# Three instructions moved at a unit's end: the copy of a product, a sum behind the banks' sums, and the forget gate's powers

## The chip, the cores and the metric

One core of a Trainium2 chip runs the whole program. The metric is device time in microseconds (us) of one execution; the kernel before takes 2236.22 us, the median of three runs.

## The reference

Two layers on 512 tokens of width 2048: a gated MLP with chunked position mixing (A), then attention with a forget gate (B). Nearly all the work is in four matrix products of fp32 data.

```python
def spatial_gating_layer(x, norm_g, w_in, v_norm_g, w_s, b_s, w_out):
    h = rms_norm(x, norm_g)
    u, v, z = jnp.split(h @ w_in, 3, axis=-1)          # w_in: 2048 x 12288
    u = jax.nn.gelu(u)
    v = rms_norm(jax.nn.gelu(v), v_norm_g)
    ...
    y = u * mixed * jax.nn.silu(z)
    return y @ w_out                                   # w_out: 4096 x 2048

def forgetting_attention_layer(x, norm_g, w_in, f_bias, q_norm_g, k_norm_g, w_out):
    h = rms_norm(x, norm_g)
    proj = h @ w_in                                    # w_in: 2048 x (4 * 2048 + 16)
    q, k, v, z, f_logit = jnp.split(
        proj, [B_WIDTH, 2 * B_WIDTH, 3 * B_WIDTH, 4 * B_WIDTH], axis=-1)
    ...
    log_f = jax.nn.log_sigmoid((f_logit + f_bias).astype(jnp.float32))
    cum = jnp.cumsum(log_f, axis=1).transpose(0, 2, 1)
    ...
    logits = logits + c_blk[..., :, None] - cum[:, :, None, :]
    ...
    y = out * jax.nn.silu(z)
    return y @ w_out                                   # w_out: 2048 x 2048
```

## The kernel before

**Units and steps.** The big products are cut into 22 units (0 to 21). Units 0 to 3 make v of layer A, 4 to 11 its u and z, 12 and 13 a part of its output projection; after these the rest of that projection is done tile by tile; units 14 to 21 make layer B's q, k, v and z (14, 16, 18 and 21 a q and k, the others a v and z). A unit makes 1024 output columns for all 512 tokens with seven block products instead of eight (a Strassen-like scheme): sums of blocks of the weights are multiplied with sums of blocks of the tokens, which lie ready in `x1h/x1l` and `x2h/x2l`. A unit has 16 steps along the contraction: eight of the first half (`ph` 0, four products each, called pP, pX, pR and pY after the PSUM tiles of two banks into which they accumulate) and eight of the second half (`ph` 1, three products: pP, pX, pY). A step is written here as (unit, half, k), so (2, 0, 1) is the second step of unit 2.

**Split numbers.** Each fp32 factor is split into a high and a low part, and a product is done as high x high, high x low, low x high: TensorE's lines L1417, L1418, L1419, two token tiles each, six matmuls to a product.

**The work for one step.** SyncE loads the weight blocks into `raw` (four blocks of 512 columns; four buffers, in parts of layer B three). VectorE adds blocks in place (`sums`, L1857, or L1859 in a second half), ScalarE copies to the high part `u_hi` in two pieces (`high`: the first piece at L905, the second at L910), VectorE subtracts to make the low part `u_lo`, also in two pieces (`low_first` L1882, `low_other` L1889). TensorE's pP and pX of a step need the first piece (`lo1_first`), pR and pY the second (`lo1_ready`). In the first half VectorE also makes a sum of three blocks, `sum_t2` (L1871, one step ahead); ScalarE issues the DMA that stores it (`store_t2`, L893, which waits for that sum and stands in its queue between the two pieces of a step) and the second half reads it back.

**The unit's end.** pP of step (u, 1, 7) finishes the unit's pP (`m6_done`). ScalarE's `end_leave` copies it to SBUF (`eU`, L1000). VectorE's `sums_end` makes three results in a row: `cA = eU + pX` (L1983), `e57 = -e57 - eU` (L1985), `eU = -eU - pY` (L1991). TensorE's first step of the next unit writes to the same banks again: its pP waits for `eU_ready`, its pX for `c21_ready` (that is `cA`), its pY for `c12_ready` (that is the last of the three). The order of its products is pP, pX, pR, pY; in units 1 and 15, which follow a unit whose last product ends later, it is pP, pX, pY, pR, and there pR waits for one more sum of VectorE (`sum_11`, L1972). After units 5 to 12 TensorE transposes a tile between the last step and the next unit (L1558). Each engine's queue is in the order of the code; nothing reorders it.

**The forget gate.** In unit 16 (b is 2) TensorE makes the forget logits, VectorE moves them out (`forget_leave`, L2278 to L2284) and ScalarE takes powers (`forget_exp`: Abs at L1268, Exp at L1270). In unit 17 (b is 3) ScalarE takes the logarithm (`forget_log`, L1274) and VectorE the running sum along the tokens (`forget_sums`, L2289 to L2293), which GpSimd stores. In the first half of unit 17 ScalarE also squares q and k (`qk_square`, L1220, steps 1 to 4) and VectorE sums the squares (`qk_sum`, L2229, steps 2 to 5).

Of the kernel before, what the change touches and what calls it, by code (L numbers as in the profile page):

```python
# [35 lines left out]
def build_trunk(nc, x, a_norm_g, a_w_in, a_v_norm_g, a_w_s, a_b_s, a_w_out,  # L36
                b_norm_g, b_w_in, b_f_bias, b_q_norm_g, b_k_norm_g, b_w_out, out):
    SEQ, D = x.shape[1], x.shape[2]
    NT = SEQ // P
# [27 lines left out]
    UB = NS  # L67
# [34 lines left out]
    with ExitStack() as ctx:  # L102
# [779 lines left out]
        def _(act):  # L882
# [7 lines left out]
            def store_t2(u, k):  # L890
                q = u * KP + k
                act.wait_ge(t2_ready, q + 1)
                act.dma_start(t2_dram[k, :, :], t2[:, q % 2, :]).then_inc(t2_stored[q % 2], 16)  # L893

            def high(u, ph, k):
                g = step_of(u, ph, k)
                hi, m = u_hi[:, u_of(g), :, :], raw_of(g)
                act.wait_ge(t_ready, g + 1)
                if g == STEPS:
                    act.wait_ge(step_done, STEPS)  # L900
                elif g == STEPS + 1:
                    act.wait_ge(tile_used, B0)
                elif g >= 2:
                    act.wait_ge(first_done, g - 1)
                act.activation(first_tiles(hi), first_tiles(m), ACT.Copy).then_inc(hi1_first, 1)  # L905
                if ph == 0 and not first(u):
                    store_t2(u, k)
                if g >= 2 and not STEPS <= g < STEPS + 2:
                    act.wait_ge(step_done, g - 1)
                act.activation(other_tiles(hi, u, ph), other_tiles(m, u, ph), ACT.Copy).then_inc(hi1_ready, 1)  # L910
# [56 lines left out]
            def middle_leave(u):  # L967
# [19 lines left out]
                act.activation(p1[:, :, :], pP, ACT.Copy).then_inc(e1_ready, 1)  # L987
                act.wait_ge(first_done, step_of(u, 0, KP - 1) + 1)
                act.activation(p57[:, :, :], pX, ACT.Copy).then_inc(e7_ready, 1)

            def end_leave(u):

                act.wait_ge(m6_done, u + 1)
                if u == 0:
                    act.wait_ge(sq_ready, KP * NT)
                if u > UB:
                    act.wait_ge(qkT_psum, turns_before(u + 1))
                    if stores_before(u + 1):
                        act.wait_ge(vz_stored, 16 * stores_before(u + 1))
                act.activation(eU[:, :, :], pP, ACT.Copy).then_inc(eU_ready, 1)  # L1000

            def v_gate(i, b):

# [100 lines left out]
            for u in range(1, NS):  # L1104
                for ph in range(2):
                    for k in range(KP):
                        high(u, ph, k)
                        if ph == 0:
                            if k == 0:
                                end_leave(u - 1)  # L1110
                                if u > VU + 1:
                                    y_leave(u - VU - 2, 1)
                            elif u <= VU:
                                if k <= 4:
                                    v_gate(u - 1, k - 1)
                            elif u <= NU and (k == 2 or k == 3):
                                z_gate(u - VU - 1, k - 2)
                        else:
                            if k == 0:
                                middle_leave(u)  # L1120
                            if u <= VU:
                                if k == 5:
                                    act.wait_ge(ws_psum, u)
                                    act.activation(ws_raw[:, :, :], pR[:, 0, :].rearrange("p (g t) -> p g t", g=4),
                                                   ACT.Copy).then_inc(ws_T_ready, 1)
                            elif u <= NU and (k == 1 or k == 2):
                                v_scale(u - VU - 1, k - 1)
                            elif u <= NU and k == 7:
                                y_leave(u - VU - 1, 0)
                            if u == NS - 1 and k >= 2:  # L1130
                                y_high(k - 2)
# [179 lines left out]
            for u in range(UB + 1, NUT):  # L1311
                b = u - UB
                turns = KIND[b] == "vz" and KIND[b - 1] == "qk"
                for ph in range(2):
                    for k in range(KP):
                        high(u, ph, k)
                        if ph == 0:
                            if k == 0:
                                end_leave(u - 1)
                                if u - 1 > UB and KIND[b - 2] == "qk" and KIND[b - 1] == "vz":  # L1320
                                    qk_turned(turns_before(u) - 1)
                            elif KIND[b - 1] == "vz":
# [6 lines left out]
                                        wf_high(n)  # L1329
                            elif k <= 4:  # L1330
                                if b == 3 and k == 1:
                                    forget_log()
                                qk_square(turns_before(u) // 4, u - 1, QK_ORDER[k - 1])
                        else:
# [3 lines left out]
                                qk_turned(turns_before(u) + k - 5)  # L1338
                            if b == 2 and k == 1:
                                wf_high(3)  # L1340
                            if b == 2 and k == KP - 1:
                                forget_exp()
                            if u == NUT - 1:
                                if k == 1:
                                    exps(0)
# [504 lines left out]
        def _(dve):  # L1850
# [233 lines left out]
            for u in range(1, NS):  # L2084
                for k in range(KP):
# [5 lines left out]
                        sums(u, 1, 0)  # L2091
                    if k == 0:
                        low(u, 0, 0)
                        sum_t2(u, 1)
                        sums_end(u - 1)
                        if u == 1:
                            sum_11(0)
                        low(u, 0, 1)
                    elif k > 1:
                        low_other(u, 0, k)  # L2100
# [249 lines left out]
            for u in range(UB + 1, NUT):  # L2350
# [3 lines left out]
                for k in range(KP):  # L2354
# [5 lines left out]
                        sums(u, 1, 0)  # L2360
                    if k == 0:
                        low(u, 0, 0)
                        sum_t2(u, 1)
                        sums_end(u - 1)
                        if u == UB + 1:
                            sum_11(UB)
                        low(u, 0, 1)
# [11 lines left out]
                            qk_norm(n, u - 1, QK_ORDER[1])  # L2379
                    elif KIND[b - 1] == "vz" and 4 <= k <= 5:  # L2380
                        z_half(u - 1, k - 4)
                    if b == 3 and k == 1:
                        forget_sums()
                for k in range(KP):
                    low_first(u, 1, k)
# [124 lines left out]
```

## Time and profile before

| | us |
|---|---|
| median of three runs (2235.53 to 2237.31) | 2236.22 |
| the profiled execution, its own time | 2239.52 |
| its span, first to last instruction | 2237.7 |
| TensorE busy, share of the span | 2211.4 (99%) |
| VectorE busy | 1713.6 (77%) |
| ScalarE busy | 1156.4 (52%) |

The granted clock of TensorE is 1.000 over the span. Busy shares of TensorE are by modelled ends: matmuls overlap, so a row of 0.39 us is followed by the next a little over 0.2 us later, and the time between starts is what a matmul costs. A row of the timeline gives start, length, engine, line, operation, output and input, and in brackets the idle time ahead of it on its engine with the work that ended the wait.

### The profile page before, as it was taken

The numbers are of one execution on the slowest core, as the hardware profiler recorded it, in microseconds if no ns is written. First come the engines' busy times: TensorE is split into PE (matmuls) and PEld (weight loads), VectorE is DVE, ScalarE is ACT, GpSimd is POOL, SyncE is SP. The second block draws the span as 40 slices with busy tenths as digits, with TensorE's granted clock in tenths as the row PEclk, the third lists the DMA queues.
The fourth block names the chain that finished last, engine by engine and source line by source line (L and its number), as shares of the span: only waits on it lengthen the run. The fifth ranks groups of instructions, "written<-read, shape, count | busy, mean of one in ns | idle before, by whom it ended". The sixth has DMA issues, their size and how long they took to land.

```text
span 2237.7 us, 27080 instructions
## 1 busy us (share of the span) xinstructions
PE 2211.4 (99%) x10197; PEld 1830.5 (82%) x10197; DVE 1713.6 (77%) x2085; ACT 1156.4 (52%) x1651; POOL 230.7 (10%) x321
## 2 busy tenths in 40 slices
PE   7999999999999999999999999999999999999999
PEld 6888888888888888888878878888888888788887
DVE  8978878877877887898753388976977888677666
ACT  6756645554554554665442455554554455443432
POOL 0011001001201200000000000110210210221100
PEclk9999999999999999999999999999999999999999
DMA  8788777878988976898875465686787798764333
GB/s 289 233 267 274 252 256 248 251 256 266 286 266 263 291 242 215 280 292 277 261 225 155 128 187 180 208 258 204 215 283 228 214 302 254 254 244 162 123 99 122
DMA packets 253794, 520.68 MB, mean 233 GB/s; under 512 B 21537, under 2 KB 37505, under 8 KB 252641
## 3 DMA queue, kind: packets, MB, share of 16 engines
q1 hardware_dynamic: 198800, 383.31, 54.9%
q0 software_dynamic: 29424, 89.47, 12.7%
q10 hardware_dynamic: 25440, 46.17, 5.4%
q8 instruction: 81, 1.33, 0.2%
q14 instruction: 49, 0.39, 0.1%
HBM read 427.58 MB, written 104.01 MB: 238 GB/s over the span
## 4 chain that ended last, share of the span: by engine, by line
PE 90%; DVE 5%; DMA 2%; ACT 1%; issue 1%; SPq 0%; POOL 0%; ACTq 0%; DVEq 0%; POOLq 0%
PE ps L1417 23%; PE ps L1419 23%; PE ps L1418 23%; PE ps L1808 2%; PE ps L1806 2%; PE ps L1807 2%; PE ps L1594 2%; PE ps L1596 2%; PE ps L1595 2%; PE ps L1722 1%; PE ps L1548 1%; PE ps L1668 1%; DVE u_lo L1882 1%; DVE raw L1857 1%; PE ps L1558 1%
## 5 line engine op out<-in xcount | busy, mean ns | idle before, releaser
L905 ACT ACTIVATE u_hi<-raw 128x1024 fp32r<-128x1024 f32 x352 | 372.5, 1058 | 475.8 <-PE ps L1419 344.2
L1882 DVE TENSOR_TENSOR u_lo<-raw,u_hi 128x1024 fp32r<-128x1024 f32 x352 | 429.9, 1221 | 211.4 <-ACT u_hi L905 211.0
L1417 PE MATMUL ps<-u_hi,x1h 128*128 128x512 f32 x1408 | 551.0, 391 | 7.1 <-DVE u_lo L1882 2.6
L1418 PE MATMUL ps<-u_lo,x1h 128*128 128x512 f32 x1408 | 548.6, 390 | 0.0
L1419 PE MATMUL ps<-u_hi,x1l 128*128 128x512 f32 x1408 | 548.5, 390 | 0.0
L1417 PE MATMUL ps<-u_hi,x2h 128*128 128x512 f32 x1056 | 418.0, 396 | 1.1 <-ACT e L987 0.7
L1419 PE MATMUL ps<-u_hi,x2l 128*128 128x512 f32 x1056 | 411.6, 390 | 0.0
L1418 PE MATMUL ps<-u_lo,x2h 128*128 128x512 f32 x1056 | 411.1, 389 | 0.0
L910 ACT ACTIVATE u_hi<-raw 128x512 fp32r<-128x512 f32 (+1 forms) x352 | 297.7, 846 | 200.6 <-PE ps L1419 166.6
L1889 DVE TENSOR_TENSOR u_lo<-raw,u_hi 128x512 fp32r<-128x512 f32 (+1 forms) x352 | 335.2, 952 | 22.6 <-ACT u_hi L910 22.1
L1417 PEld LDWEIGHTS ps<-u_hi,x1h 128*128 128x128 f32 x1408 | 264.8, 188 | 65.4 <-DVE u_lo L1882 6.3
L1419 PEld LDWEIGHTS ps<-u_hi,x1l 128*128 128x128 f32 x1408 | 264.7, 188 | 55.3
L1418 PEld LDWEIGHTS ps<-u_lo,x1h 128*128 128x128 f32 x1408 | 264.8, 188 | 54.2
L1417 PEld LDWEIGHTS ps<-u_hi,x2h 128*128 128x128 f32 x1056 | 198.3, 188 | 42.1 <-issue 1.6
L1419 PEld LDWEIGHTS ps<-u_hi,x2l 128*128 128x128 f32 x1056 | 198.2, 188 | 41.9
L1418 PEld LDWEIGHTS ps<-u_lo,x2h 128*128 128x128 f32 x1056 | 198.4, 188 | 39.9
L1857 DVE TENSOR_TENSOR raw<-raw 128x1024 f32<-128x1024 f32 x176 | 214.3, 1218 | 18.0 <-DMA raw<-in_b_w_in_dram 15.8
L1859 DVE TENSOR_TENSOR raw<-raw 128x512 f32<-128x512 f32 x176 | 120.6, 685 | 1.2 <-DMA raw<-t_rows 1.2
L2138 DVE TENSOR_TENSOR w_lo<-w_raw,w_hi 128x512 fp32r<-128x512 f32 x64 | 44.0, 691 | 97.0 <-ACT w_hi L1140 96.9
L2445 DVE TENSOR_TENSOR accb<-ps,accb 128x1024 f32<-128x1024 f32 x64 | 78.2, 1222 | 47.5 <-PE ps L1808 45.7
L1871 DVE TENSOR_TENSOR t<-raw 128x512 f32<-128x512 f32 x160 | 109.4, 684 | 0.7
L1806 PE MATMUL ps<-w_hi,y_s 128*128 128x512 f32 x256 | 104.3, 407 | 0.0
(238 smaller groups left out, 2467.7 us busy)
## 6 DMA issues: line engine op xcount, KB each, us to landing
raw<-in_a_w_in_dram SPq DMA_DIRECT2D x280, 512.0 KB, 4.7
raw<-in_b_w_in_dram SPq DMA_DIRECT2D x184, 512.0 KB, 4.8
t_rows<-t ACTq DMA_DIRECT2D x176, 256.0 KB, 5.6
raw<-t_rows SPq DMA_DIRECT2D x176, 256.0 KB, 5.1
raw<-in_a_w_out_dram SPq DMA_DIRECT2D x48, 512.0 KB, 5.4
w_raw<-in_a_w_out_dram SPq DMA_DIRECT2D x64, 256.0 KB, 3.4
w_raw<-in_b_w_out_dram SPq DMA_DIRECT2D x64, 256.0 KB, 2.8
vz<-vz_rows POOLq DMA_DIRECT2D x16, 512.0 KB, 4.8
```

The source lines that it names most:

```text
L905: act.activation(first_tiles(hi), first_tiles(m), ACT.Copy).then_inc(hi1_first, 1)
L910: act.activation(other_tiles(hi, u, ph), other_tiles(m, u, ph), ACT.Copy).then_inc(hi1_ready, 1)
L1417: pe.matmul(dst[:, t, :], a, u_hi[:, s, pos, :], start=first, stop=False, skip_group_check=more)
L1418: pe.matmul(dst[:, t, :], a, u_lo[:, s, pos, :], start=False, stop=False, skip_group_check=more)
L1419: mm = pe.matmul(dst[:, t, :], b, u_hi[:, s, pos, :], start=False, stop=last, skip_group_check=more)
L1806: pe.matmul(dst[:, t, :], a, w2_hi[:, n % R, :], start=(k == 0), stop=False)
L1857: dve.tensor_tensor(m[:, 0:2, :], m[:, 0:2, :], m[:, 1:3, :], ALU.add).then_inc(t_ready, 1)
L1859: dve.tensor_tensor(m[:, 0, :], m[:, 3, :], m[:, 2, :], ALU.subtract if is_out(u) else ALU.add)\
L1871: dve.tensor_tensor(t2[:, q % 2, :], raw_of(g)[:, 0, :], raw_of(g)[:, 2, :], ALU.add)\
L1882: dve.tensor_tensor(first_tiles(lo), first_tiles(m), first_tiles(hi), ALU.subtract)\
L1889: dve.tensor_tensor(other_tiles(lo, u, ph), other_tiles(m, u, ph), other_tiles(hi, u, ph), ALU.subtract).then_inc(lo1_ready, 1)
L2445: dve.tensor_tensor(o, (pP, pX)[th], o, ALU.add).then_inc(half_added, 1)
```

## The change

`end_leave` of unit u-1 moves in ScalarE's queue from behind both pieces of `high(u, 0, 0)` to between them, ahead of the store there (for every u but 0 and 14). On VectorE `sum_t2(u, 1)` moves from ahead of `sums_end(u - 1)` to behind it. `forget_exp` moves from the last step of unit 16 to step (17, 0, 1), right ahead of `forget_log`, and `forget_sums` from step (17, 0, 1) to step (17, 0, 3). The queues of TensorE, GpSimd and SyncE hold the same rows in the same order as before.

```diff
             def high(u, ph, k):
...
                 act.activation(first_tiles(hi), first_tiles(m), ACT.Copy).then_inc(hi1_first, 1)
+                if ph == 0 and k == 0 and u > 0 and u != UB:
+                    end_leave(u - 1)
                 if ph == 0 and not first(u):
                     store_t2(u, k)
...
                         if ph == 0:
                             if k == 0:
-                                end_leave(u - 1)
                                 if u > VU + 1:
                                     y_leave(u - VU - 2, 1)
...
                             if k == 0:
-                                end_leave(u - 1)
                                 if u - 1 > UB and KIND[b - 2] == "qk" and KIND[b - 1] == "vz":
...
                                 if b == 3 and k == 1:
+                                    forget_exp()
                                     forget_log()
                                 qk_square(turns_before(u) // 4, u - 1, QK_ORDER[k - 1])
...
-                            if b == 2 and k == KP - 1:
-                                forget_exp()
...
                     if k == 0:
                         low(u, 0, 0)
+                        sums_end(u - 1)
                         sum_t2(u, 1)
-                        sums_end(u - 1)
...
-                    if b == 3 and k == 1:
+                    if b == 3 and k == 3:
                         forget_sums()
```

The last hunk but one stands twice in the code, for units 1 to 13 and for 15 to 21.

ScalarE's queue on entering unit 2, before (the two pieces of a step are the rows of L905 and L910, the store is L893, the copy of pP is the row with `eU_60<-ps0`):

```order
L905 ACTIVATE u_hi_56<-raw_55 128x2x512
L893 DMA t2_rows<-t2_69 128x512
L910 ACTIVATE u_hi_56<-raw_55 128x2x512
L1000 ACTIVATE eU_60<-ps0 128x1024
L905 ACTIVATE u_hi_56<-raw_55 128x2x512
L893 DMA t2_rows<-t2_69 128x512
L910 ACTIVATE u_hi_56<-raw_55 128x2x512
```

and in the changed kernel, whose lines have other numbers (L916 and L923 are the pieces, L904 the copy):

```order
L916 ACTIVATE u_hi_56<-raw_55 128x2x512
L904 ACTIVATE eU_60<-ps0 128x1024
L893 DMA t2_rows<-t2_69 128x512
L923 ACTIVATE u_hi_56<-raw_55 128x2x512
L916 ACTIVATE u_hi_56<-raw_55 128x2x512
L893 DMA t2_rows<-t2_69 128x512
L923 ACTIVATE u_hi_56<-raw_55 128x2x512
```

The copy of pP has come ahead of the store and of the second piece of step (2, 0, 0).

VectorE's queue at the same place, before (`u_lo_57` rows are the low parts, `t2_69` the sum of three blocks):

```order
L1882 TENSOR_TENSOR u_lo_57<-raw_55,u_hi_56 128x2x512
L1889 TENSOR_TENSOR u_lo_57<-raw_55,u_hi_56 128x2x512
L1871 TENSOR_TENSOR t2_69<-raw_55 128x512
L1983 TENSOR_TENSOR cA_61<-eU_60,ps0 128x1024
L1985 SCALAR_TENSOR_TENSOR e57_59<-e57_59,eU_60 128x1024
L1991 SCALAR_TENSOR_TENSOR eU_60<-eU_60,ps1 128x1024
L1882 TENSOR_TENSOR u_lo_57<-raw_55,u_hi_56 128x2x512
L1889 TENSOR_TENSOR u_lo_57<-raw_55,u_hi_56 128x2x512
```

and in the changed kernel:

```order
L1881 TENSOR_TENSOR u_lo_57<-raw_55,u_hi_56 128x2x512
L1888 TENSOR_TENSOR u_lo_57<-raw_55,u_hi_56 128x2x512
L1982 TENSOR_TENSOR cA_61<-eU_60,ps0 128x1024
L1984 SCALAR_TENSOR_TENSOR e57_59<-e57_59,eU_60 128x1024
L1990 SCALAR_TENSOR_TENSOR eU_60<-eU_60,ps1 128x1024
L1870 TENSOR_TENSOR t2_69<-raw_55 128x512
L1881 TENSOR_TENSOR u_lo_57<-raw_55,u_hi_56 128x2x512
L1888 TENSOR_TENSOR u_lo_57<-raw_55,u_hi_56 128x2x512
```

The sum of three blocks has gone behind the three sums of the unit's end; the second low piece of step (2, 0, 0) still stands ahead of them all.

ScalarE's queue from the last step of unit 16 to step (17, 0, 1), before (rows with `f_rows_87` are the forget gate's, `stg_82` the squares; a table load is a row of its own):

```order
L1268 ACTIVATE f_rows_87<-f_rows_87,gains_121 16x512
L1270 ACT_TABLE_LOAD
L1270 ACTIVATE f_rows_87<-f_rows_87 16x512
L905 ACTIVATE u_hi_56<-raw_55 128x2x512
L893 DMA t2_rows<-t2_69 128x512
L910 ACTIVATE u_hi_56<-raw_55 128x2x512
L1000 ACTIVATE eU_60<-ps0 128x1024
L905 ACTIVATE u_hi_56<-raw_55 128x2x512
L893 DMA t2_rows<-t2_69 128x512
L910 ACTIVATE u_hi_56<-raw_55 128x2x512
L1274 ACT_TABLE_LOAD
L1274 ACTIVATE f_rows_87<-f_rows_87 16x512
```

and in the changed kernel, up to the squares of step (17, 0, 1):

```order
L904 ACTIVATE eU_60<-ps0 128x1024
L893 DMA t2_rows<-t2_69 128x512
L923 ACTIVATE u_hi_56<-raw_55 128x2x512
L916 ACTIVATE u_hi_56<-raw_55 128x2x512
L893 DMA t2_rows<-t2_69 128x512
L923 ACTIVATE u_hi_56<-raw_55 128x2x512
L1269 ACTIVATE f_rows_87<-f_rows_87,gains_121 16x512
L1271 ACT_TABLE_LOAD
L1271 ACTIVATE f_rows_87<-f_rows_87 16x512
L1275 ACT_TABLE_LOAD
L1275 ACTIVATE f_rows_87<-f_rows_87 16x512
L1221 ACTIVATE stg_82<-cA_61,rstd_119 128x512 x2
```

All three forget rows and both table loads stand now in step (17, 0, 1), behind its second piece and ahead of its squares.

## Rows read from the trace of the kernel before

**Rows 1.** The page, part 1: busy time, share of the span, instructions
```profile
PE 2211.4 (99%) x10197; PEld 1830.5 (82%) x10197; DVE 1713.6 (77%) x2085; ACT 1156.4 (52%) x1651; POOL 230.7 (10%) x321
```

**Rows 2.** The groups by line: TensorE's L1417, idle time ahead and what ended it
```profile
L1417 PE MATMUL ps<-u_hi,x1h 128*128 128x512 f32 x1408 | 551.0, 391 | 7.1 <-DVE u_lo L1882 2.6 <-DVE cA L1983 1.8 <-DVE x1l L1904 1.5
```

**Rows 3.** Timeline: ScalarE, VectorE and TensorE entering unit 2
```profile
173.28 1.06 ACT L910 ACTIVATE u_hi<-raw 128x1024 fp32r<-128x1024 f32 x1 [0.24 <-PE ps L1419]
174.63 1.03 ACT L1000 ACTIVATE eU<-ps 128x1024 f32<-128x1024 f32 x1 [0.29 <-PE ps L1419]
174.74 1.22 DVE L1889 TENSOR_TENSOR u_lo<-raw,u_hi 128x1024 fp32r<-128x1024 f32 x1
175.88 0.68 DVE L1871 TENSOR_TENSOR t<-raw 128x512 f32<-128x512 f32 x1
176.48 1.22 DVE L1983 TENSOR_TENSOR cA<-eU,ps 128x1024 f32<-128x1024 f32 x1
...
177.16 0.39 PE L1417 MATMUL ps<-u_hi,x1h 128*128 128x512 f32 x1
...
178.51 0.39 PE L1417 MATMUL ps<-u_hi,x1h 128*128 128x512 f32 x1
...
178.74 1.21 DVE L1991 SCALAR_TENSOR_TENSOR eU<-eU,ps 128x1024 f32<-128x1024 f32 x1
...
179.88 1.22 DVE L1882 TENSOR_TENSOR u_lo<-raw,u_hi 128x1024 fp32r<-128x1024 f32 x1
...
182.59 0.39 PE L1417 MATMUL ps<-u_hi,x1h 128*128 128x512 f32 x1
```

**Rows 4.** Timeline: entering unit 6, behind the transposes
```profile
485.13 1.03 ACT L1000 ACTIVATE eU<-ps 128x1024 f32<-128x1024 f32 x1 [0.30 <-PE ps L1419]
...
489.91 0.39 PE L1417 MATMUL ps<-u_hi,x1h 128*128 128x512 f32 x1
```

**Rows 5.** Timeline: entering unit 15
```profile
1393.69 1.03 ACT L1000 ACTIVATE eU<-ps 128x1024 f32<-128x1024 f32 x1 [0.30 <-PE ps L1419]
...
1397.57 0.39 PE L1417 MATMUL ps<-u_hi,x1h 128*128 128x512 f32 x1
```

**Rows 6.** Timeline: entering unit 16
```profile
1474.85 1.03 ACT L1000 ACTIVATE eU<-ps 128x1024 f32<-128x1024 f32 x1 [1.19 <-PE ps L1419]
...
1477.68 1.22 DVE L1889 TENSOR_TENSOR u_lo<-raw,u_hi 128x1024 fp32r<-128x1024 f32 x1
...
1480.69 0.50 PE L1417 MATMUL ps<-u_hi,x1h 128*128 128x512 f32 x1 [1.20 <-DVE cA L1983]
```

**Rows 7.** Timeline: entering unit 17
```profile
1563.72 1.00 ACT L1000 ACTIVATE eU<-ps 128x1024 f32<-128x1024 f32 x1
...
1564.86 0.47 PE L1417 MATMUL ps<-u_hi,x1h 128*128 128x512 f32 x1 [1.14 <-ACT eU L1000]
...
1567.05 0.51 PE L1417 MATMUL ps<-u_hi,x1h 128*128 128x512 f32 x1 [0.56 <-DVE cA L1983]
```

**Rows 8.** Timeline: ScalarE's forget rows of unit 16, squares of unit 17
```profile
1559.25 0.72 ACT L1268 ACTIVATE f_rows<-f_rows,gains 16x512 f32<-16x512 f32 x1 [4.90 <-DVE f_rows L2282]
...
1559.99 1.28 ACT L1270 ACT_TABLE_LOAD   x1
...
1561.29 0.63 ACT L1270 ACTIVATE f_rows<-f_rows 16x512 f32<-16x512 f32 x1
...
1569.18 1.32 ACT L1220 ACTIVATE stg<-cA,rstd 128x512 f32<-128x512 f32 x2
```

**Rows 9.** Timeline: unit 17, VectorE in steps 1 to 3, TensorE's step 2
```profile
1573.31 0.67 DVE L2289 TENSOR_TENSOR f_rows<-f_rows 16x512 f32<-16x512 f32 x1
...
1575.70 1.19 DVE L1882 TENSOR_TENSOR u_lo<-raw,u_hi 128x1024 fp32r<-128x1024 f32 x1
...
1576.94 0.50 PE L1417 MATMUL ps<-u_hi,x1h 128*128 128x512 f32 x1
...
1581.00 1.22 DVE L1882 TENSOR_TENSOR u_lo<-raw,u_hi 128x1024 fp32r<-128x1024 f32 x1
```

More of the change, by code:

```diff
@@ L893, in store_t2, with end_leave @@
                 act.dma_start(t2_dram[k, :, :], t2[:, q % 2, :]).then_inc(t2_stored[q % 2], 16)
+            def end_leave(u):
+                act.wait_ge(m6_done, u + 1)
+                if u == 0:
+                    act.wait_ge(sq_ready, KP * NT)
+                if u > UB:
+                    act.wait_ge(qkT_psum, turns_before(u + 1))
+                    if stores_before(u + 1):
+                        act.wait_ge(vz_stored, 16 * stores_before(u + 1))
+                act.activation(eU[:, :, :], pP, ACT.Copy).then_inc(eU_ready, 1)
             def high(u, ph, k):
@@ L989, in middle_leave @@
                 act.activation(p57[:, :, :], pX, ACT.Copy).then_inc(e7_ready, 1)
[L991 to L1000, printed above, removed]
             def v_gate(i, b):
@@ L2362, in _ @@
                         low(u, 0, 0)
+                        sums_end(u - 1)
                         sum_t2(u, 1)
-                        sums_end(u - 1)
                         if u == UB + 1:
```

## The prediction

> **What bounds the kernel now.** I read the busy shares first: TensorE is busy for 2211.4 of 2237.7 us [rows 1], so all that a change of order can give back is the other 26.3 us. Then the groups by line, to see who ends TensorE's waits: the line that opens each product has only 7.1 us of them, 1.8 us for `cA` and 2.6 us for low parts [rows 2]. Last the timeline at the ends of units, where the moved instructions stand. Unit 2's end is the pattern: pP's copy starts at 174.63 after ScalarE idled 0.29 us for TensorE, the second piece of the next unit's first step having run ahead of it at 173.28; VectorE then does the second low piece, the sum of three blocks and `cA` without a pause (174.74, 175.88, 176.48), and `cA` ends at 177.70; TensorE's next pX starts at 178.51 without a wait [rows 3]. So `cA` has 0.8 us to spare there, and the copy of pP cannot start earlier than it does, since it waits for the product itself. Only two unit ends show a wait: unit 16's, 1.20 us for `cA` [rows 6], and unit 17's, 1.14 us for the copy of pP and 0.56 us for `cA` [rows 7].
>
> Units of measure from the same rows: a step of the first half takes 182.59 - 177.16 = 5.43 us, a product 1.36; VectorE's 128x1024 sums start 1.13 us apart (178.74 to 179.88) and take 1.22; the sum of three blocks takes 0.60 from start to start [rows 3]. After a wait the first matmul takes 0.50 instead of 0.39 us [rows 6], so each wait costs 0.11 more than its length.
>
> **Part 1, pP's copy between the pieces, entering units 2 to 5 and 18 to 21.** The second piece now stands behind a copy that waits for pP. It starts when the copy ends, 174.63 + 1.03 = 175.66, and ends at 176.72, where before it ended at 174.34. On VectorE `low_other` waits for that piece, and `sums_end` is queued behind `low_other`. So `low_other` starts near 176.75 instead of 174.74; `cA`, no longer behind the sum of three blocks, follows 1.13 later at 177.88 instead of 176.48, and ends at 179.10. The move on VectorE gives back 0.60 of the 2.0 us that the move on ScalarE takes. TensorE wants it at 178.51: 0.59 late, with the restart 0.7 us. The second and third sums follow 1.13 apart, in time for pY, which stands two products after pX. The sum of three blocks then ends near 177.88 + 3 x 1.13 + 0.68 = 181.95, and `low_first` of the second step near 183.1; TensorE, now 0.7 late, wants that at 183.3, so this holds with 0.2 to spare. Units 3 to 5 and 19 and 21 show the same idle time ahead of pP's copy, and 18 and 20 the same distances from the copy on: 8 x 0.7 = 5.6 us. Bounds: if a copy overlaps the one before it by 0.3, 0.4 us each; if VectorE answers 0.3 later, 1.0.
>
> **Units 6 to 13.** TensorE transposes between the units, so its pX comes at 489.91 for a copy that starts at 485.13, 4.78 us later instead of 178.51 - 174.63 = 3.88 [rows 4]. The new chain from the copy's start to `cA`'s end is 179.10 - 174.63 = 4.47: hidden, by 0.3 us. I take 0; without that cover it would be 0.3 us each.
>
> **Units 15 and 1.** There pY stands ahead of pR. In unit 15 `cA` ends at 1393.69 + 4.47 = 1398.16, pX wants it at 1397.57 [rows 5]: 0.6. pY would start at 1399.64 and the last of the three sums ends at 1400.42: 0.75 more. pR would start at 1401.9 and `sum_11`, now behind the sum of three blocks, ends at 1400.42 + 0.60 + 1.13 = 1402.15: 0.25 more. With three restarts 1.95 us. Unit 1 follows a unit whose last step has a product more, so all wants come 1.36 later: only 0.1 and 0.25 are left, 0.6 us with restarts. Bounds for both together 1.5 and 3.
>
> **Unit 16.** Here VectorE reaches `low_other` at 1477.68, late for another reason and later than the second piece would now be there (1474.85 + 1.03 + 1.06 = 1476.94). So only the gain acts: `cA` moves up by the sum of three blocks, 0.60, and the wait of 1.20 us shrinks by it [rows 6]: -0.6 us (bounds -1.2 and 0).
>
> **Part 2, the powers, unit 17.** Before, Abs, a table load and Exp held ScalarE at the end of unit 16 (1559.25 to 1561.92) [rows 8], and pP's copy came late: 1.14 and 0.56 us of wait [rows 7]. A matmul's row is 0.39 long while starts are 5.43 / 24 = 0.23 apart, so a wait is 0.16 longer than its idle time: 2.0 us in all. This goes; the usual 0.7 takes its place: -1.3. But in step (17, 0, 1) ScalarE now has Abs 0.72, load 1.28, Exp 0.63, load 1.28, a logarithm of Exp's size 0.63 and the squares 1.32, together 5.86 us [rows 8], ahead of the first piece of step (17, 0, 2). They start behind the second piece of step 1, whose queue is held by the store of the moved sum of three blocks. With P the start of unit 17's first product, that sum ends at P + 4.79 (unit 2: 181.95 - 177.16), the piece not before P + 5.85, the six not before P + 11.7, the first piece of step 2 at P + 12.8, its low part at P + 14.0. TensorE wants it at P + 0.7 + 2 x 5.43 = P + 11.6: 2.4 us late, and more by the issue of the store, which no row here prices alone. I take 2.7, plus 0.1; of the wait there before some 0.3 us (1567.05 + 3 x 1.36 + 5.43 = 1576.56 against 1576.94) goes [rows 7, 9]. Net 2.5.
>
> The Trainium skill, "ScalarE: Activation LUTs", What ACT_TABLE_LOAD costs, adds a drain of about 1.38 us to each load of 1.28 us. The trace disagrees: Exp starts at 1561.29, 0.02 us after the load ends [rows 8]. By the page's figure two loads would make that wait 2.8 us longer, an estimate, and the kernel 2249.9 us.
>
> **Part 3, `forget_sums` two steps later.** It costs VectorE 1575.70 - 1573.31 = 2.39 us. From step 2 of unit 17 VectorE's `low_first` rows are 1581.00 - 1575.70 = 5.30 us apart against TensorE's 5.43, and the row at 1581.00 ends at 1582.22 for a step that TensorE starts at 1576.94 + 0.11 + 5.43 = 1582.48 [rows 9]: about 0.3 to spare, since the sums of squares fill steps 2 to 5. In step 1, where it stood, no sum of squares stands. In step 3 it pushes `low_first` of step 4 by 2.39 against 0.3 of room: 2.1 us, plus 0.1. GpSimd stores the result later and takes its powers later; unit 17's norms, which wait for them, begin in step 6.
>
> Unit 17 in all: -1.3 + 2.5 + 2.2 = +3.4 us (bounds 1.5 and 5).
>
> **Sum.** 5.6 + 1.95 + 0.6 - 0.6 + 3.4 = 10.9 us. Against the profiled execution's own 2239.52 us that is 2250.4; the median of the runs is 3.3 lower, so the forecast is 2236.2 + 10.9 = 2247 us. The bounds give 3.2 + 1.5 - 1.2 + 1.5 = 5.0 and 8.0 + 3.0 + 0 + 5.0 = 16.0 us, 2241 to 2252.
>
> **The rivals.** Faster: what ScalarE does later is nowhere the last thing waited for. At unit 2 that needs the second piece through by 176.1 instead of 176.7 [rows 3], in unit 17 the first piece of step 2 by P + 10.4 instead of P + 12.8; then the 2.0 us of unit 17's end and the 0.6 of unit 16 come back and nothing is paid: 2233.6 us. For it: `cA` had 0.8 us to spare. Against: the chain is rows in queue order, each with its measured length. 4 in 100.
>
> No change that can be told: the unit ends cost nothing, only unit 17 does, near 2240 us; decided by the same 0.6 us at unit 2. 9 in 100, half of them above 0.2%.
>
> Worse: VectorE doesn't catch up, and the 0.2 us to spare at second steps and 0.3 at units 6 to 13 are used up; 0.3 to 0.6 us for each of eight units or more: 2250 to 2252 us. For it: the two margins are small. 12 in 100.
>
> One table load instead of two: Exp and the logarithm share a table; then unit 17's ScalarE chain is 1.28 us shorter: 2245.7 us. The change's queue shows two loads. The Trainium skill, "ScalarE: Activation LUTs", Table sets, names a set that has both functions. 6 in 100.
>
> A load with a drain behind it when two follow each other: bounded by one load's length again, 1.28 us each, 2249.6 us. 5 in 100, for the trace shows no drain at either place.
>
> **How the numbers follow.** The forecast has 64 in 100, with 2243.5 to 2250.5 as its own range. 0.2%, 4.5 us, is about what a measurement of this kernel can tell from no change: faster is under 2231.7, slower over 2240.7. The faster rival's own time lies inside that band, so faster has 2 in 100; same has its other half, half of the second rival and the lower end of the forecast, 11; slower 87. The range of 8 in 10 leaves out the faster rival, most of the second one and the far end of the worse one: 2241.5 to 2251.5 us.
>
> **What would show it.** In the changed profile pP's copy starts as far behind pP as before; the second piece of each unit's first step starts about 1 us after it; TensorE waits 0.4 to 0.6 us for `cA` entering units 2 to 5, 15 and 17 to 21 and not entering 6 to 13; the line that opens a product has some 6 us for `cA` where it had 1.8, two waits of 2 to 3 us for low parts in unit 17, at steps 2 and 4, and none for the copy of pP. I am wrong if the second piece runs ahead of the copy, if `cA` has no wait at unit 2, or if step (17, 0, 4) starts on time.

## The result, and the profile after

The changed kernel takes 2247.73 us, the median of four runs (2245.55 to 2249.37), against 2236.46 for four runs of the kernel before beside it (2235.53 to 2237.31). The ratio on record is 1.0046, with a 95% interval of 1.0034 to 1.0057: slower by 10.3 us, while the two medians as they stand differ by 11.3. The profiled execution took 2245.55 us, its span is 2243.7, and the granted clock is 1.000.

The page, part 1, of the changed kernel, for [rows 1]:

```profile
PE 2214.3 (99%) x10197; PEld 1829.6 (82%) x10197; DVE 1713.8 (76%) x2085; ACT 1152.5 (51%) x1651; POOL 233.0 (10%) x321
```

The instruction counts are the same, and no engine's busy time differs by more than 4 us. Next the group of the line that opens a product, in the view by lines, for [rows 2]:

```profile
L1416 PE MATMUL ps<-u_hi,x1h 128*128 128x512 f32 x1408 | 552.3, 392 | 11.8 <-DVE u_lo L1881 6.5 <-DVE cA L1982 3.7 <-DVE x1l L1903 1.5
```

and two rows of TensorE's waits (us in total, times, longest):

```profile
PE ps L1416 <- DVE u_lo L1881: 6.5, 5, 2.4
PE ps L1416 <- DVE cA L1982: 3.7, 10, 0.4
```

The idle time ahead of this line has gone from 7.1 to 11.8 us: ten short waits for `cA` of 0.37 us where there were two, and 3.9 us more for low parts. The copy of pP has no row any more.

Waits as listed understate the loss, so I took the start of each product in both traces and looked where their distance grows:

| place | growth of the distance, after less before, us |
|---|---|
| entering units 2, 3, 4, 5 and 18, 19, 20, 21 | 0.67 to 0.71 each, 5.5 together |
| entering units 6 to 13 | 0 |
| entering units 1 and 15 | 0.6 each |
| entering unit 16 | -1.4 |
| entering unit 17 | -1.6 |
| step (17, 0, 2) | +2.34 |
| step (17, 0, 4) | +2.13 |
| these together | +8.2 |

(5.5 + 1.2 - 1.4 - 1.6 + 2.34 + 2.13 = 8.2.) The spans differ by 6.0; the rest are steps at places that the change doesn't touch: -0.87 at the program's start, +0.36 in unit 8, -0.46 in unit 13, -0.97 in the tiles ahead of unit 14 and -0.3 behind unit 21. All but the one in unit 8 show up between traces of the kernel before as well (experiments, last), and that one is missing from two later traces of the changed kernel.

Entering unit 2, in the timeline of the changed kernel, for [rows 3]:

```profile
174.34 1.03 ACT L904 ACTIVATE eU<-ps 128x1024 f32<-128x1024 f32 x1 [1.60 <-PE ps L1418]
175.26 1.05 ACT L923 ACTIVATE u_hi<-raw 128x1024 fp32r<-128x1024 f32 x1
176.34 1.22 DVE L1888 TENSOR_TENSOR u_lo<-raw,u_hi 128x1024 fp32r<-128x1024 f32 x1 [1.81 <-ACT u_hi L923]
177.49 1.21 DVE L1982 TENSOR_TENSOR cA<-eU,ps 128x1024 f32<-128x1024 f32 x1
178.76 0.50 PE L1416 MATMUL ps<-u_hi,x1h 128*128 128x512 f32 x1 [0.37 <-DVE cA L1982]
180.88 0.68 DVE L1870 TENSOR_TENSOR t<-raw 128x512 f32<-128x512 f32 x1
```

This is the change read from its bracketed idle times. The copy starts when pP is there, as before: 174.34 and 174.63 are the same moment, for this trace runs 0.29 ahead here. But ScalarE now idles 1.60 us ahead of it, where it did the second piece before, so VectorE idles 1.81 for that piece, `cA` follows late, and TensorE is listed as idle for it for 0.37 us. pX, which stood 3.88 behind the copy, stands 178.76 - 174.34 = 4.42 behind it: 0.54 more, and with the slower first matmul behind a wait (0.50 us long in place of 0.39) 0.67. The sum of three blocks follows late; TensorE waits for nothing of that here.

Entering unit 6, behind TensorE's transposes, for [rows 4]:

```profile
487.57 1.03 ACT L904 ACTIVATE eU<-ps 128x1024 f32<-128x1024 f32 x1 [1.60 <-PE ps L1418]
...
492.35 0.39 PE L1416 MATMUL ps<-u_hi,x1h 128*128 128x512 f32 x1
```

The distance is 4.78 us as before and there is no wait: the same delay, hidden. Entering unit 15, for [rows 5]:

```profile
1398.24 1.22 DVE L1982 TENSOR_TENSOR cA<-eU,ps 128x1024 f32<-128x1024 f32 x1
1400.34 0.39 PE L1416 MATMUL ps<-u_hi,x1h 128*128 128x512 f32 x1
1400.51 1.21 DVE L1990 SCALAR_TENSOR_TENSOR eU<-eU,ps 128x1024 f32<-128x1024 f32 x1
1401.87 0.47 PE L1416 MATMUL ps<-u_hi,x1h 128*128 128x512 f32 x1
1402.24 1.21 DVE L1971 TENSOR_TENSOR e<-e,ps 128x1024 f32<-128x1024 f32 x1
1403.51 0.50 PE L1416 MATMUL ps<-u_hi,x1h 128*128 128x512 f32 x1
```

The three rows of TensorE are pX, pY and pR of step (15, 0, 0). pX takes `cA` 0.9 us after its end, without a wait; pY and pR are 1.53 and 1.64 behind the one ahead instead of 1.36. And unit 17, for [rows 7 to 9]:

```profile
1566.11 0.50 PE L1416 MATMUL ps<-u_hi,x1h 128*128 128x512 f32 x1 [0.37 <-DVE cA L1982]
1569.33 1.06 ACT L923 ACTIVATE u_hi<-raw 128x1024 fp32r<-128x1024 f32 x1 [4.71 <-DVE t L1870]
1570.29 0.71 ACT L1269 ACTIVATE f_rows<-f_rows,gains 16x512 f32<-16x512 f32 x1
1571.02 1.28 ACT L1271 ACT_TABLE_LOAD   x1
1572.31 0.63 ACT L1271 ACTIVATE f_rows<-f_rows 16x512 f32<-16x512 f32 x1
1572.96 1.28 ACT L1275 ACT_TABLE_LOAD   x1
1574.25 0.63 ACT L1275 ACTIVATE f_rows<-f_rows 16x512 f32<-16x512 f32 x1
1574.79 1.32 ACT L1221 ACTIVATE stg<-cA,rstd 128x512 f32<-128x512 f32 x2
1576.02 1.04 ACT L916 ACTIVATE u_hi<-raw 128x1024 fp32r<-128x1024 f32 x1
1577.09 1.23 DVE L1881 TENSOR_TENSOR u_lo<-raw,u_hi 128x1024 fp32r<-128x1024 f32 x1 [3.58 <-ACT u_hi L916]
1578.37 0.50 PE L1416 MATMUL ps<-u_hi,x1h 128*128 128x512 f32 x1 [2.43 <-DVE u_lo L1881]
...
1587.76 0.68 DVE L2288 TENSOR_TENSOR f_rows<-f_rows 16x512 f32<-16x512 f32 x1
1590.16 1.19 DVE L1881 TENSOR_TENSOR u_lo<-raw,u_hi 128x1024 fp32r<-128x1024 f32 x1
1591.40 0.50 PE L1416 MATMUL ps<-u_hi,x1h 128*128 128x512 f32 x1 [1.84 <-DVE u_lo L1881]
```

ScalarE sits idle for 4.71 us, until VectorE's delayed sum of three blocks lets the store out of its queue, and then has 5.7 us of work (1570.29 to 1576.02) ahead of the piece that TensorE needs next; two steps later VectorE's running sum ends at 1590.16, and the low part that TensorE wants starts only there. The entry costs one wait of 0.37 in place of 1.14 and 0.56.

### The profile page after: what moved, and what is told of

Same layout as the page of the kernel before. It is cut to its first block, busy times and chain, and to the rows that moved or that the text cites. A ratio compares the mean times of both kernels' runs of the same rounds, so it can differ in the third digit from the quotient of the medians.

```text
span 2243.7 us, 27080 instructions
## 1 busy us (share of the span) xinstructions
PE 2214.3 (99%) x10197; PEld 1829.6 (82%) x10197; DVE 1713.8 (76%) x2085; ACT 1152.5 (51%) x1651; POOL 233.0 (10%) x321
## 4 chain that ended last, share of the span: by engine, by line
PE 90%; DVE 5%; ACT 2%; issue 2%; DMA 1%; POOL 0%; ACTq 0%; SPq 0%; DVEq 0%; POOLq 0%
PE ps L1416 23%; PE ps L1418 23%; PE ps L1417 23%; PE ps L1593 2%; PE ps L1595 2%; PE ps L1594 2%; PE ps L1807 2%; PE ps L1805 2%; PE ps L1806 2%; PE ps L1721 1%; PE ps L1547 1%; PE ps L1667 1%; DVE u_lo L1881 1%; DVE raw L1856 1%; PE ps L1636 1%
## 5 line engine op out<-in xcount | busy, mean ns | idle before, releaser
L916 ACT ACTIVATE u_hi<-raw 128x1024 fp32r<-128x1024 f32 x352 | 372.4, 1058 | 439.3 <-PE ps L1418 281.5
L1416 PE MATMUL ps<-u_hi,x1h 128*128 128x512 f32 x1408 | 552.3, 392 | 11.8 <-DVE u_lo L1881 6.5
L1417 PE MATMUL ps<-u_lo,x1h 128*128 128x512 f32 x1408 | 548.5, 390 | 0.0
L923 ACT ACTIVATE u_hi<-raw 128x512 fp32r<-128x512 f32 (+1 forms) x352 | 297.4, 845 | 231.2 <-PE ps L1418 109.0
L1417 PE MATMUL ps<-u_lo,x2h 128*128 128x512 f32 x1056 | 411.1, 389 | 0.0
L1417 PEld LDWEIGHTS ps<-u_lo,x1h 128*128 128x128 f32 x1408 | 264.8, 188 | 53.7
L1417 PEld LDWEIGHTS ps<-u_lo,x2h 128*128 128x128 f32 x1056 | 198.4, 188 | 39.8
```

What stands on the lines that cost most here:

```text
L1416: pe.matmul(dst[:, t, :], a, u_hi[:, s, pos, :], start=first, stop=False, skip_group_check=more)
L1417: pe.matmul(dst[:, t, :], a, u_lo[:, s, pos, :], start=False, stop=False, skip_group_check=more)
```

## The experiments

My theory was that all of the loss is queue order at three kinds of place: unit ends, where the second piece waits behind pP's copy; ScalarE's six forget and square rows in step (17, 0, 1); and VectorE's running sum in step (17, 0, 3). The rival theories were that the moved store on ScalarE's queue does it (then VectorE's swap alone costs), and that the forget part costs by itself. The edits are given against the kernel before, where nothing else is said.

**Unit ends alone**, both moves there, the forget gate as before:

```diff
             def high(u, ph, k):
...
+                if ph == 0 and k == 0 and u > 0 and u != UB:
+                    end_leave(u - 1)
...
-                                end_leave(u - 1)
...
-                        sum_t2(u, 1)
                         sums_end(u - 1)
+                        sum_t2(u, 1)
```

> Only the unit ends are changed (pP's copy between the pieces, the sum of three blocks behind the three sums); the forget gate stays as before. Queue theory: cA stands behind the second low piece, that behind the second high piece, that behind pP's copy; 0.67 us lost entering each of units 2 to 5 and 18 to 21, 0.6 entering 1 and 15, nothing entering 6 to 13, 1.4 us won entering 16, and in unit 17 about 1.3 lost beside the waits of before: +6.5 us, 2243. Store theory (only the later sum of three blocks and its store cost): the same +6.5 here, told apart by the two kernels that make one of the two moves. Unit 17 theory (the whole loss sits in unit 17): no change, 2236.5.

Measured: 2245.04 us against 2238.16, ratio 1.0032 (1.0019 to 1.0045), +7.1 us. The unit ends cost what they cost in the change, but for unit 16, where 0.58 is won, since this trace has the wait of [rows 6]; in unit 17 pP starts 0.69 earlier, pX loses 0.79, and step 2 loses 1.01.

**The forget gate alone**:

```diff
+                                    forget_exp()
                                     forget_log()
...
-                            if b == 2 and k == KP - 1:
-                                forget_exp()
...
-                    if b == 3 and k == 1:
+                    if b == 3 and k == 3:
                         forget_sums()
```

> Only the forget gate's moves; the unit ends as before. Queue theory: entering unit 17 the 2.0 us of waits go; in step 1 the second piece isn't held by a later sum of three blocks, so ScalarE's six rows fit and the first piece of step 2 is in time (0.3 won); step 4 still waits some 0.8 us for VectorE's running sum: -1.6 us, 2235. If the powers cost on their own what they cost in the changed kernel (waits of 2.4 and 1.8 us in unit 17): +2.5 us, 2239.

Measured: 2236.38, ratio 0.9992 (0.9983 to 1.0002), -1.8 us. By itself this part costs nothing: unit 17's entry gains 2.1, step 2 gains 0.38, step 4 loses 0.89. That step, in TensorE's timeline of this kernel:

```profile
1585.53 0.50 PE L1416 MATMUL ps<-u_hi,x1h 128*128 128x512 f32 x1 [0.61 <-DVE u_lo L1881]
```

The rival that the forget part costs by itself falls. So does a plain sum of the halves: 7.1 - 1.8 = 5.3 us is less than the 10 of both together. They meet in unit 17: its entry and steps 2 and 4 give -0.69 + 0.79 + 1.01 = +1.1 us with the first half, -2.1 - 0.38 + 0.89 = -1.6 with the second, and -1.6 + 2.34 + 2.13 = +2.9 with both, 3.4 more than their sum.

**VectorE's swap alone**:

```diff
-                        sum_t2(u, 1)
                         sums_end(u - 1)
+                        sum_t2(u, 1)
```

> Only VectorE's swap: the three sums ahead of the sum of three blocks. Queue theory: cA ends 0.6 us earlier at each unit end, which counts only entering 16 (0.6 won of the wait of 1.2) and 17 (0.6 won), 0.9 lost in step 2 of unit 17 as the logarithm starts later: -0.3 us, 2236. Store theory: the loss of the changed kernel's unit ends is here, +5 to +8 us, 2242 to 2244.

Measured: 2236.87, ratio 0.9995 (0.9986 to 1.0005), -1.1 us. `cA` comes 0.6 earlier entering units 16 and 17, the two places with a wait for it; step (17, 0, 2) loses 1.0, since the store, the piece and the logarithm behind it are later by the swap. At the unit ends nothing is lost: the store theory falls.

**ScalarE's move alone**, the lines of the first experiment that move `end_leave`, with VectorE's order as before. 

> Only ScalarE's move: pP's copy between the pieces, the sum of three blocks ahead of the three sums as before. Queue theory: cA comes 0.6 us later still than in the changed kernel: about 1.25 us lost entering each of units 2 to 5 and 18 to 21, 0.3 entering each of 6 to 13 whose margin was 0.3, 0.9 each entering 1 and 15, 0.8 won entering 16, 1 lost entering 17: +15 us, 2251. Store theory: no change, 2236.5.

Measured: 2253.61, ratio 1.0070 (1.0053 to 1.0086), +15.6 us. The row of its waits for `cA`, its copy and its pX entering unit 2:

```profile
PE ps L1417 <- DVE cA L1983: 10.7, 10, 1.9
...
176.04 1.03 ACT L904 ACTIVATE eU<-ps 128x1024 f32<-128x1024 f32 x1 [1.60 <-PE ps L1419]
...
181.06 0.50 PE L1417 MATMUL ps<-u_hi,x1h 128*128 128x512 f32 x1 [0.97 <-DVE cA L1983]
```

The wait is 0.60 longer than in the change, as long as the sum of three blocks that stands ahead of `cA` again, and units 6 to 13 lose 0.37 each: their cover is used up. So the ScalarE move is what costs, and the swap gives a part of it back.

**The change again**, five runs, nothing edited. 

> The changed kernel once more. The starts of its products against those of before account for 8.1 us (0.6 at units 1 and 15, 0.68 at eight others, -1.4 at 16, +2.9 in unit 17), the medians differ by 11.3. Queue theory alone: +8.1 us in the median, 2244.6. Clock theory: the waits of 2.4 and 1.8 us in unit 17 now and then bring a stretch at the lower clock, so some runs have a mean clock of 0.998 and are 3 to 4 us longer, others 1.000: median 2244.6 to 2248, and a mean clock under 1.000 only in the longer runs.

Measured: 2247.44 (2245.61 to 2248.22) against 2237.95, ratio 1.0044 (1.0031 to 1.0056), +9.8 us. The median is where the clock theory put it, but the clock doesn't sort the runs: 2248.22 and 2247.55 us have a mean clock of 0.998, 2247.44 and 2247.34 have 1.000, and the shortest, 2245.61, has 0.999. The profiled run of 2248.22 us ends 2.7 us behind the first profile of the change: 1.4 of it are lost entering unit 16, 1.05 in step (14, 0, 4) at the lower clock, and in unit 17 nothing is left over (last section).

**The change, with `cA` ahead of the second low piece**, against the changed kernel:

```diff
                 dve.tensor_tensor(cA[:, :, :], eU[:, :, :], pX, ALU.add).then_inc(c21_ready, 1)
+                if u + 1 != UB and u + 1 < NUT:
+                    low_other(u + 1, 0, 0)
...
-                        low(u, 0, 0)
+                        low_first(u, 0, 0)
                         sums_end(u - 1)
```

(The last hunk stands twice in the code.)

> The changed kernel with one thing else: cA stands ahead of the second low piece of the next unit's first step, the other two sums behind it. ScalarE's queue is as in the change. Queue theory: cA needs only pP's copy and comes 1.8 us earlier, so the waits entering units 1 to 5, 15 and 18 to 21 go (6.6 us less than the change), 16 and 17 lose their wait for cA too (1.3 less), unit 17's waits at steps 2 and 4 stay: +0.2 to +1.5 us against before, 2237 to 2238. If pP's copy itself or the second piece were what TensorE waits for: +8 us, 2244.6.

Measured: 2239.41, ratio 1.0008 (0.9999 to 1.0017), +1.8 us. Entering unit 2:

```profile
176.44 1.03 ACT L904 ACTIVATE eU<-ps 128x1024 f32<-128x1024 f32 x1 [1.60 <-PE ps L1418]
177.37 1.05 ACT L923 ACTIVATE u_hi<-raw 128x1024 fp32r<-128x1024 f32 x1
177.90 1.22 DVE L1982 TENSOR_TENSOR cA<-eU,ps 128x1024 f32<-128x1024 f32 x1 [1.27 <-PE ps L1418]
179.04 1.22 DVE L1888 TENSOR_TENSOR u_lo<-raw,u_hi 128x1024 fp32r<-128x1024 f32 x1
...
180.32 0.39 PE L1416 MATMUL ps<-u_hi,x1h 128*128 128x512 f32 x1
```

The copy and the second piece stand as in the change, but `cA` no longer queues behind the low part of that piece; pX is 3.88 behind the copy again, and all ten waits for `cA` are gone. What costs at the unit ends is thus `cA` behind that low part on VectorE, not the late piece itself. Of the waits in unit 17, the one in step 2 stays, 2.50 us; step 4 loses only 0.54, because this trace has a stretch at the lower clock right behind step 2, which takes up most of the wait in step 4 (last section).

**The running sum alone**:

```diff
-                    if b == 3 and k == 1:
+                    if b == 3 and k == 3:
                         forget_sums()
```

> Only the running sum moves, from step 1 to step 3 of unit 17; powers and unit ends as before. Prediction's part 3: step 4 waits about 2.0 us for VectorE, the 0.3 us at step 2 go: +1.8 us, 2238. If room in steps 2 to 5 hides it: -0.3 us, 2236.

Measured: 2237.35, ratio 1.0002 (0.9992 to 1.0011), +0.4 us; I had expected more. In its trace step 2 gains 0.38 and step 4 loses 0.67: 0.29 net. The two rows are the low part of step (17, 0, 2), early now that the running sum isn't ahead of it, and TensorE's step 4:

```profile
1570.52 1.23 DVE L1882 TENSOR_TENSOR u_lo<-raw,u_hi 128x1024 fp32r<-128x1024 f32 x1 [0.41 <-ACT u_hi L905]
...
1584.84 0.50 PE L1417 MATMUL ps<-u_hi,x1h 128*128 128x512 f32 x1 [0.38 <-DVE u_lo L1882]
```

**Another place for the powers**: behind pP's copy in step (17, 0, 0), with VectorE's swap entering unit 16 alone and the running sum where it was:

```diff
                                 end_leave(u - 1)
+                                if b == 3:
+                                    forget_exp()
...
-                            if b == 2 and k == KP - 1:
-                                forget_exp()
...
+                        if u == UB + 2:
+                            sums_end(u - 1)
                         sum_t2(u, 1)
-                        sums_end(u - 1)
+                        if u != UB + 2:
+                            sums_end(u - 1)
```

> From the kernel before: the powers stand behind pP's copy of unit 16, in step (17, 0, 0), the logarithm and the running sum stay in step (17, 0, 1); the three sums go ahead of the sum of three blocks entering unit 16 alone. Queue theory: the 2.0 us of waits entering unit 17 go and ScalarE is through with the powers about 1 us after the unit's first product starts, in time for its next pieces; 0.6 us less entering 16: -2.6 us, 2233.9. If the three rows only move the wait to step 1 or 2 of unit 17: -0.5 to +1 us.

Measured: 2235.23 (2232.51 to 2238.29) against 2237.95, ratio 0.9989 (0.9980 to 0.9998), -2.5 us: the best of all, a little faster than both kernels. The Abs, the load and the Exp of unit 17, and TensorE's pP and pX of its first step:

```profile
1557.75 0.70 ACT L1268 ACTIVATE f_rows<-f_rows,gains 16x512 f32<-16x512 f32 x1
1558.47 1.28 ACT L1270 ACT_TABLE_LOAD   x1
1559.34 0.39 PE L1417 MATMUL ps<-u_hi,x1h 128*128 128x512 f32 x1
1559.77 0.63 ACT L1270 ACTIVATE f_rows<-f_rows 16x512 f32<-16x512 f32 x1
1560.70 0.49 PE L1417 MATMUL ps<-u_hi,x1h 128*128 128x512 f32 x1
```

Both products start without a wait, 1.36 apart, and no later step of the unit waits more than before: the 2.1 us are had without a price, where ScalarE has room. What the swap is worth entering unit 16 this trace can't show, since the wait of [rows 6] is not in it.

**The kernel before, two more executions, and the change, one**, for what belongs to an execution alone. 

> The kernel before, a second look. In two kernels that leave everything up to unit 16 as it was (the forget gate's moves alone, the running sum alone) TensorE did not wait entering unit 16, where the first trace of before shows 0.28 and 1.20 us behind late weights. If that wait belongs to one execution and not to the kernel: none here, the unit's first two products start 1.9 to 2.0 us earlier against the first trace; the change then costs 0.67 us entering 16 as elsewhere, and 10.1 us in all. If it belongs to the kernel: the same 1.5 us of idle time here, and the change's sum stays 8.1 us.

> The kernel before, a third look, for the same question as the second and for the clock: its one wait of over 1.5 us inside a unit is the 1.75 us in step (14, 0, 4); a mean clock under 1.000 goes with slower matmuls right behind that wait, 1.5 us in all, and nowhere else. If the clock falls without a wait ahead, slower matmuls stand elsewhere.

> The changed kernel, a third look: waits of 0.37 us and a restart entering 2 to 5, 16 to 21, none entering 6 to 13; two waits of about 2 us in unit 17. Entering 16 the wait is for cA again, with or without late weights ahead. Slower matmuls, if any, only behind the waits in step (14, 0, 4) and in unit 17, some 1.6 us each.

Measured: 2236.48, 2237.38 and 2244.76 us. The start of unit 16 in the kernel before, second trace, TensorE's pP and pX:

```profile
1476.41 0.39 PE L1417 MATMUL ps<-u_hi,x1h 128*128 128x512 f32 x1
...
1477.77 0.49 PE L1417 MATMUL ps<-u_hi,x1h 128*128 128x512 f32 x1
```

and in its third trace pX:

```profile
1478.47 0.50 PE L1417 MATMUL ps<-u_hi,x1h 128*128 128x512 f32 x1 [0.49 <-DVE cA L1983]
```

The wait of 1.20 us in [rows 6] is one of that execution: here it is none and 0.49. Its cause stands in the traces: VectorE's addition for the unit's second step, which stands in its queue ahead of the low parts of the first and of `cA`, waits for the DMA of its weights. In the first trace of before and in the second the row is

```profile
1475.40 1.23 DVE L1857 TENSOR_TENSOR raw<-raw 128x1024 f32<-128x1024 f32 x1 [4.45 <-DMA raw<-in_b_w_in_dram]
...
1472.48 1.22 DVE L1857 TENSOR_TENSOR raw<-raw 128x1024 f32<-128x1024 f32 x1 [2.49 <-DMA raw<-in_b_w_in_dram]
```

and in the third it waits for 3.15 us. The same idle time is 4.1 to 5.1 us in three more traces (both moves at the unit ends, the swap alone, the change's second profile) and 2.2 to 3.5 in all others. Between the three traces of before the distance also changes by 0.8 at the program's start, by 0.6 in unit 13 and by 0.9 ahead of unit 14. The third profile of the change has the same waits as the first, 3.7 us in ten for `cA` and 6.7 us for low parts; its second has 4.0 and 5.7.

## Why the prediction was right, and which of its terms were not

The time came out 0.7 us from the forecast, but partly by errors that cancel, which is luck. The difference says more than the time, for the kernel before, 2236.22 us in the forecast, came to 2237.95 and 2238.16 in the larger groups beside the experiments: 10.9 us were forecast, and the two ratios give 10.3 and 9.8.

**Part 1, units 2 to 5 and 18 to 21: right.** 0.67 to 0.71 us each where 0.7 was worked out, by the chain as told. The experiments show it link by link: the swap alone doesn't cost, ScalarE's move alone costs 1.27 at a unit end (1.14 and the restart), both cost 0.67, and with `cA` taken out from behind the low part it is 0.

**Units 6 to 13: right.** 0; the cover is shown by ScalarE's move alone, which puts the sum of three blocks, 0.60 us, into the chain again and then costs 0.37 each.

**Units 15 and 1.** Unit 1's 0.6 was right. For unit 15 the step "pX wants it at 1397.57" failed: the start in [rows 5] is that of pP, for unit 14 too has a product more in its last step, and pX came 1.36 later. Unit 15 is like unit 1, 0.6 in place of 1.95.

**Unit 16.** The term -0.6 took a wait for a property of the kernel that was one of an execution. Against the first trace of before the first profile of the change gains 1.4 us, since it had no such lateness; against the second trace of before, which has no wait there, it loses 0.57, nearly what the other unit ends lose; against the third, with 0.49, about nothing (-0.1). The change's second profile, whose weights come late as well (5.07 us of idle time on VectorE), loses 2.0 against the second trace of before. So the term lies between -1.4 and +2.0 by the executions that one compares, and a single trace couldn't give it. Why the weights come late in some executions no run here shows.

**Part 2, the powers: right in kind and size.** The entry gave -1.6 for -1.3 (the restarts of the two waits that go were left out), step 2 cost 2.34 for 2.5. The two loads both ran, and what follows them starts 0.01 us after (1571.02 + 1.28 against 1572.31): neither of the rivals on the loads came. The Trainium skill, "ScalarE: Activation LUTs", Table sets, names one set with Exp and the logarithm, so that one load could do; the trace shows two loads, of 1.28 us each. But this price is one of the two halves together: the forget part alone gains 0.38 at this step, because then the sum of three blocks is not late and ScalarE gets to the six rows earlier.

**Part 3, the running sum.** The cost is right in the change, 2.13 for 2.2 us. The reason given, "pushes `low_first` of step 4 by 2.39 against 0.3 of room", was not: alone the move loses 0.67 at step 4, for with nothing in step 1 VectorE reaches step 2 about 2.0 us earlier (2.39 less the 0.41 that it idles for the piece). The powers by themselves take little of that lead, since the forget part alone loses 0.89 at step 4. Behind the delayed sum of three blocks they take all of it: in the change VectorE idles 3.58 us for the late piece of step 2, and then nearly the whole of the running sum shows.

**The sum.** With no wait at unit 16 before, the terms are 5.5 + 0.57 + 0.6 x 2 + 2.9 = 10.2 us, between the two ratios. Measured less forecast is then -1.35 for unit 15, +1.2 for unit 16, -0.5 for unit 17 and -0.1 for the eight unit ends.

**The signs.** The second piece starts 0.92 us behind the copy, `cA` has its wait at unit 2, and step (17, 0, 4) is late, as foretold. But the ten waits for `cA` come to 3.7 us, where some 6 were expected, and stand at units 2 to 5 and 16 to 21 instead of 2 to 5, 15 and 17 to 21; the wait in step (17, 0, 4) is 1.84, less than 2.

**The rivals.** The faster one is out: the second piece was not through by 176.1 at unit 2 and the piece of step 2 was late. That the unit ends cost nothing is out by ten waits, the worse one by units 6 to 13 and by second steps that start on time.

**What stays open.** Whether 7.1 or 8.4 us (the sum of its steps, with unit 16 at 0.57) is the price of the unit ends alone, the interval of 4 to 10 us can't tell. No run has the unit ends and the powers without the running sum, so what each of the two takes of the 3.4 us in unit 17 is read from waits, not measured apart.

## What to carry to other kernels

Ahead of a copy that waits for the last product there is idle time on its engine, and independent work belongs into it: putting the copy first brings the copy nothing, since it waits for the product anyhow, and makes everything behind it late. When two moves use the same slack, here ScalarE's and VectorE's in the first steps of unit 17, price them together: one alone cost 1.1 us there, the other gained 1.6, both together cost 2.9. And a wait seen in one profile may belong to that execution; look at a second one before a term rests on it, and check which product a start belongs to by its place in the row of products.

## What the runs showed of the hardware that was not expected

The granted clock fell for a few us behind long waits of TensorE, in some executions and not in others. In the profile of the changed kernel's second group of runs, two windows, ahead of the wait in step (17, 0, 2) and right behind it (length; busy time of TensorE, weight loads, VectorE, ScalarE, GpSimd; then the clock, DMA share, GB/s):

```profile
1570.00:1578.70 8.70, 8.63 (x38) 6.76 (x37) 5.79 (x6) 6.64 (x9) 0.00 (x0) 1.00 0.68 237
1581.00:1584.00 3.00, 2.96 (x8) 2.36 (x9) 3.00 (x4) 1.96 (x3) 0.00 (x0) 0.57 0.03 8
```

and the same place in the first profile:

```profile
1578.30:1581.30 3.00, 2.93 (x13) 2.42 (x14) 3.00 (x5) 1.99 (x3) 0.00 (x0) 1.00 0.04 8
```

Two rows of the disturbed stretch, and the start of step (17, 0, 4):

```profile
1581.04 0.50 PE L1416 MATMUL ps<-u_hi,x1h 128*128 128x512 f32 x1 [2.41 <-DVE u_lo L1881]
...
1582.61 0.63 PE L1417 MATMUL ps<-u_lo,x1h 128*128 128x512 f32 x1
...
1594.08 0.50 PE L1416 MATMUL ps<-u_hi,x1h 128*128 128x512 f32 x1 [0.27 <-DVE u_lo L1881]
```

Eight matmuls stand in 3 us instead of thirteen, and a granted clock near 0.5 of full speed is the lower of its two levels, 1.2 GHz. It cost 1.6 us there on top of the wait of 2.41, which was as long (2.43) in the first profile, at clock 1.00. But the loss didn't last: step (17, 0, 4) waits for VectorE's low part, which was no later for it, so its wait is 0.27 here and 1.84 in the first profile, and over unit 17 the two profiles differ by less than 0.1 us. In the same profile the clock fell behind the wait of 1.79 us in step (14, 0, 4) too; the wait that follows there is only 0.21 us in the first profile, and 1.05 us stayed lost.

The same was seen in the kernel with `cA` ahead (0.54 behind step (17, 0, 2)), with ScalarE's move alone (0.51 behind unit 17's entry) and with the forget part alone (0.63 behind a wait of 2.09 in step (14, 0, 4)); of four profiles with the long wait in step (17, 0, 2) two had it. What decides it no run here shows. It doesn't account for the spread of the changed kernel's times: of its first four runs the two longest, 2249.37 and 2248.60 us, have a mean clock of 0.998 and the others 1.000, but the five later runs do not follow that order, and late weights at unit 16 alone are worth 1.4 us between two profiles.
